# The joint of two layers worked in token halves

### Which function is being tuned?

```python
def rmsnorm(x, g):
    xf = x.astype(jnp.float32)
    y = xf * lax.rsqrt(jnp.mean(xf * xf, axis=-1, keepdims=True) + EPS) * g.astype(jnp.float32)
...
def modulate(h, shift, scale):
    return h * (1 + scale) + shift
...
def swiglu(h, w_gate_up, w_down):
    gt, up = jnp.split(h @ w_gate_up, 2, axis=-1)
    return (jax.nn.silu(gt) * up) @ w_down
...
        x = x + g2 * channel_mixer(hx, layer, ...)        # layer 0, latent tokens
        xc = xc + cg2 * channel_mixer(hc, layer, ...)     # layer 0, context tokens
...
        px = modulate(rmsnorm(x, norm1_g[layer]), sh1, sc1) @ w_in[layer]          # layer 1
        pc = modulate(rmsnorm(xc, norm1_g[layer]), csh1, csc1) @ w_in[layer]
...
# columns of w_in: q, k, v, o (512 each), g (16 gates), f (Fourier, 256), cu and cg (convolution, 256 each)
```

### Which lines change?

The down products of layer 0 go to half banks: latent tiles in banks 0 to 3, context tiles in banks 4 to 7. In the first and in the last unit the latent halves come first. The residual, the squares, the sum, the root, the reciprocal and the tiles of layer 1's first norm are done for the latent half and then for the context half. The stream and the outputs of layer 1 begin with f, cu and cg, of which f0, f1, cu0 and cu1 are formed together in banks 2 to 5; g, which needs the context, follows, then one q head, then the gates gi and gf.

```diff
@@ stream @@
-            for name, i, at, w in IN_UNITS:
+            for name, i, at, w in IN_UNITS if layer == 0 else IN_UNITS[1:4] + IN_UNITS[:1] + IN_UNITS[4:]:
@@ proj_outputs @@
-            units = [("g", 0), ("f", 0), ("f", 1), ("gi", 0), ("gf", 0), ("cu", 0), ("cu", 1), ("cg", 0), ("cg", 1)]
-            units += [("q", h) for h in range(MH)] + [("k", h) for h in range(MH)]
+            if layer == 0:
+                units = [("g", 0), ("f", 0), ("f", 1), ("gi", 0), ("gf", 0), ("cu", 0), ("cu", 1), ("cg", 0), ("cg", 1)]
+                units += [("q", h) for h in range(MH)]
+            else:
+                units = [("f", 0), ("f", 1), ("cu", 0), ("cu", 1), ("cg", 0), ("cg", 1), ("g", 0)]
+                units += [("q", 0), ("gi", 0), ("gf", 0)] + [("q", h) for h in range(1, MH)]
+            units += [("k", h) for h in range(MH)]
...
+        TOGETHER = [3, 4]
+
+        def first_unit(layer):
+
+            return place["f" if layer else "g", layer, 0]
...
+        JOINT = {0: 4, 1: 5, 2: 6, 3: 7}
+
+        def down_part(m, p):
+
+            return bank[4 * (1 - p) + m // 2][:, m % 2 * CTX:(m % 2 + 1) * CTX]
...
+        def proj_bank(layer, n):
+
+            return bank[2 + n if layer else 2] if n < TOGETHER[layer] and (layer or n == 2) else bank[n % 2]
@@ TensorE @@
+            def joint_sum(p, tiles):
+
+                c = HALVES[p]
+                for k in tiles:
+                    pe.wait_ge(sq_ready[1][0], (1 - p) * KT + max(k + 1, 2))
+                    last = mm(bank[1 - p][:, c], ones, sq[:, k, c], start=k == 0, stop=k == KT - 1)
+                    if k == KT - 1:
+                        last.then_inc(ssq_done, 1)
@@ projections @@
                 for k in range(KT):
                     pe.wait_ge(h_ready[layer][0], k + 1)
-                    for n in range(3):
+                    for n in range(TOGETHER[layer]):
                         last = share(n, w[n], k)
                         if k == KT - 1:
                             last.then_inc(proj_mm[layer], 1)
-                for n in range(3, len(outputs_of[layer])):
+                    if layer and k == 1:
+                        joint_sum(0, range(6, KT))
+                for n in range(TOGETHER[layer], len(outputs_of[layer])):
...
-                    pe.wait_ge(proj_ready[layer], n - 1)
+                    if layer and n < 6:
+                        pe.wait_ge(root_ready, norm_no(1, 0) + n - 4)
+                    else:
+                        pe.wait_ge(proj_ready[layer], n - 1)
...
                     for k in range(KT):
+                        if layer and kind == "g":
+                            pe.wait_ge(h_ready[1][0], KT + k + 1)
                         last = share(n, w, k)
@@ down products, all units but the last @@
-                        for m in range(KT) if i else [4, 5, 6, 7, 0, 1, 2, 3]:
-                            if i == 0 and m % 2 == 0:
-                                pe.wait_ge(act0_ready, NHT - 2 if m >= 4 else NHT - 1 + m // 2)
-                            last = exact(bank[m][:, :], [v[:, j, m * P:(m + 1) * P] for v in w],
-                                         [v[:, i % 4, :] for v in a0], i == 0, False)
+                        for m, p in [(m, p) for m in range(KT) for p in (0, 1)] if i else [(m, p) for p in (0, 1) for m in range(KT)]:
+                            if i == 0 and m % 4 == 0:
+                                pe.wait_ge(act0_ready, NHT - 2 if p == 0 else NHT - 1 + m // 4)
+                            last = exact(down_part(m, p), [v[:, j, m * P:(m + 1) * P] for v in w],
+                                         [v[:, i % 4, HALVES[p]] for v in a0], i == 0 and m % 2 == 0, False)
@@ the last down unit @@
-                for m in range(KT):
-                    for i in range(NHT - 2, NHT):
-                        last = exact(bank[m][:, :], [t[:, i % 2, m * P:(m + 1) * P] for t in w],
-                                     [t[:, i % 4, :] for t in a0], False, i == NHT - 1)
-                    last.then_inc(down0_mm, 1)
-                    if m == KT - 2:
-                        norm_sum(1, 0, range(KT - 3))
-                norm_sum(1, 0, range(KT - 3, KT))
+                for p in (1, 0):
+                    c = HALVES[p]
+                    for m in range(KT):
+                        for i in range(NHT - 2, NHT):
+                            last = exact(down_part(m, p), [t[:, i % 2, m * P:(m + 1) * P] for t in w],
+                                         [t[:, i % 4, c] for t in a0], False, i == NHT - 1 and m % 2 == 1)
+                        last.then_inc(down0_mm, 1)
+                        if p == 0 and m == 3:
+                            joint_sum(1, range(KT))
+                joint_sum(0, range(6))
@@ ScalarE @@
+            def joint_norm():
...
+                def tiles(p, after):
+                    c = HALVES[p]
+                    sc.wait_ge(ssq_done, norm_no(1, 0) + 1 - p)
+                    act_fn(rstd[:, c], bank[1 - p][:, c], ACT.Sqrt, bias=eps, scale=1.0 / D).then_inc(root_ready, 1)
+                    for k in range(KT):
+                        sc.wait_ge(xr_ready[1][0], (1 - p) * KT + k + 1)
+                        act_fn(hH[:, k, c], hpre[:, k % 2, c], ACT.Identity,
+                               bias=mod[:, 1, k, p:p + 1]).then_inc(hh_ready[1][0], 1)
+                        after(k)
+
+                def after_latent(k):
+                    if k in JOINT:
+                        square(0, JOINT[k])
+                    if k == 5:
+                        high_to(first_unit(1) + 3)
+
+                warm(ACT.Sqrt)
+                for m in range(KT):
+                    square(1, m)
+                for m in range(4):
+                    square(0, m)
+                tiles(1, after_latent)
+                tiles(0, lambda k: None)
@@ VectorE @@
+            def joint_norm():
...
+                def tiles(p, after):
+                    c = HALVES[p]
+                    dve.wait_ge(root_ready, norm_no(1, 0) + 1 - p)
+                    link(V.reciprocal(rstd[:, c], rstd[:, c]))
+                    for k in range(KT):
+                        if k >= 2:
+                            low(p, k - 2)
+                            dve.wait_ge(h_ready[1][0], (1 - p) * KT + k - 1)
+                        V.scalar_tensor_tensor(hpre[:, k % 2, c], xT[:, k, c], amp[:, 1, 0, k, p:p + 1], rstd[:, c],
+                                               ALU.mult, ALU.mult).then_inc(xr_ready[1][0], 1)
+                        after(k)
+                    low(p, KT - 2)
+                    low(p, KT - 1)
+
+                def after_latent(k):
+                    if k in JOINT:
+                        residual_half(0, JOINT[k])
+
+                for m in range(KT):
+                    residual_half(1, m)
+                low_to(first_unit(1) + 2)
+                for m in range(4):
+                    residual_half(0, m)
+                dve.wait_ge(amp_ready[1][0], 1)
+                tiles(1, after_latent)
+                low_to(first_unit(1) + 3)
+                tiles(0, lambda k: None)
...
-                n0 = place["g", layer, 0]
-                low_to(n0 + SPL + 1)
+                n0 = first_unit(layer)
+                low_to(n0 + SPL + 1 + layer)
                 gates(layer)
                 low_to(n0 + SPL + 3)
                 convolution(layer)
```

More of the change, by code:

```diff
@@ L502, in consumed @@
                 n = i - 2 * GU
-                return down0_mm, 2 * (n + 1) if n < DN - 1 else NHT - 2 + KT
+                return down0_mm, 2 * (n + 1) if n < DN - 1 else NHT - 2 + 2 * KT
             return proj_mm[layer], max(m + 1 for m, (kind, j) in enumerate(outputs_of[layer]) if unit_of(kind, j) == (name, i))
@@ L511, in build @@
         LATER = {1: 5, 3: 6, 6: 7}
+        JOINT = {0: 4, 1: 5, 2: 6, 3: 7}
+        def down_part(m, p):
+            return bank[4 * (1 - p) + m // 2][:, m % 2 * CTX:(m % 2 + 1) * CTX]
         def norm_no(layer, i):
-            return {(0, 0): 1, (0, 1): 2, (1, 0): 4, (1, 1): 5}[layer, i]
+            return {(0, 0): 1, (0, 1): 2, (1, 0): 4, (1, 1): 6}[layer, i]
         def half_count(p, m):
@@ L527, in sum_bank @@
             return bank[7] if layer == 0 and i == 0 else bank[0]
-        def proj_bank(n):
-            return bank[2] if n == 2 else bank[n % 2]
+        def proj_bank(layer, n):
+            return bank[2 + n if layer else 2] if n < TOGETHER[layer] and (layer or n == 2) else bank[n % 2]
         def head_bank(h):
@@ L655, in share @@
                         tok = slice(i[1] * P, (i[1] + 1) * P)
-                        return exact(proj_bank(n)[:, 0:256], [t[:, k, tok] for t in (hH, hL)], [t[:, k, :] for t in w],
+                        return exact(proj_bank(layer, n)[:, 0:256], [t[:, k, tok] for t in (hH, hL)], [t[:, k, :] for t in w],
                                      k == 0, k == KT - 1)
@@ L659, in share @@
                     j = (i % 2) * P
```

(60 more changed lines are left out.)

### Where does the old version spend its time?

The page is one execution under the profiler, slowest core; times in us unless marked ns, Lnnn a source line. Parts: engine busy times, 40 slices in busy tenths (PEclk is TensorE's granted clock), DMA queues, the critical chain, the costliest instruction groups (busy, mean ns, idle before and its releaser), DMA issues.

```text
span 1732.2 us, 22044 instructions
## 1 busy us (share of the span) xinstructions
PE 1668.1 (96%) x8407; PEld 1339.3 (77%) x8407; DVE 1150.5 (66%) x1250; ACT 906.4 (52%) x885; POOL 0.2 (0%) x4
## 2 busy tenths in 40 slices
PE   5999999999999999798989999999999999999998
PEld 2688658988888887688578888888888888888886
DVE  3784455622223333793458889898988989898887
ACT  3523533422222223634347677676767767676775
POOL 0000000000000000000000000000000000000000
PEclk9999999999999999899999999999999999999999
DMA  9526483333322223143837989797998979799894
GB/s 352 165 85 218 146 307 109 96 97 98 97 98 91 81 84 97 49 147 121 312 126 254 336 303 388 283 383 290 387 370 301 388 285 383 289 388 369 302 388 165
DMA packets 212966, 399.64 MB, mean 231 GB/s; under 512 B 8064, under 2 KB 80040, under 8 KB 212904
## 3 DMA queue, kind: packets, MB, share of 16 engines
q1 hardware_dynamic: 212464, 398.61, 64.5%
q10 hardware_dynamic: 440, 0.15, 0.0%
HBM read 397.69 MB, written 1.05 MB: 230 GB/s over the span
## 4 chain that ended last, share of the span: by engine, by line
PE 92%; DVE 3%; ACT 2%; DMA 1%; issue 1%; ACTq 0%; DVEq 0%
PE bank L1024 19%; PE bank L598 12%; PE bank L599 12%; PE bank L600 12%; PE bank L1077 10%; PE bank L1028 9%; PE bank L1083 5%; PE bank L623 2%; PE bank L752 2%; PE bank L973 1%; PE bank L735 1%; PE bank L998 1%; DMA raw<-in_w_in_dram 1%; PE bank L979 1%; DVE wL L1483 1%
## 5 line engine op out<-in xcount | busy, mean ns | idle before, releaser
L1939 DVE TENSOR_TENSOR wL<-raw,wH 128x2048 fp32r<-128x2048 f32 x262 | 594.1, 2287 | 85.8 <-ACT wH L1406 85.5
L1406 ACT ACTIVATE wH<-raw 128x2048 fp32r<-128x2048 f32 x262 | 500.5, 1917 | 149.8 <-PE bank L1028 77.2
L1024 PE MATMUL bank<-wH,hTeH 128*128 128x512 f32 x704 | 281.2, 399 | 0.5 <-DVE hTeL L1898 0.5
L1024 PE MATMUL bank<-wH,hTeL 128*128 128x512 f32 x704 | 278.1, 395 | 0.0
L1483 DVE TENSOR_TENSOR wL<-raw,wH 128x2048 fp32r<-128x2048 f32 (+1 forms) x67 | 151.1, 2257 | 189.8 <-ACT wH L1129 189.6
L598 PE MATMUL bank<-hH,wH 128*128 128x512 f32 (+1 forms) x624 | 232.9, 373 | 15.9 <-DVE wL L1483 8.9
L599 PE MATMUL bank<-hL,wH 128*128 128x512 f32 (+1 forms) x624 | 231.8, 371 | 0.0
L600 PE MATMUL bank<-hH,wL 128*128 128x512 f32 (+1 forms) x624 | 231.7, 371 | 0.0
L1129 ACT ACTIVATE wH<-raw 128x2048 fp32r<-128x2048 f32 (+1 forms) x67 | 126.2, 1883 | 139.8 <-PE bank L600 127.7
L1028 PE MATMUL bank<-wL,hTeH 128*128 128x512 f32 x704 | 193.0, 396 | 0.0
L1028 PEld LDWEIGHTS bank<-wL,hTeH 128*128 128x128 f32 x704 | 132.2, 188 | 32.1 <-DVE wL L1939 0.2
(11 more groups left out here) (253 smaller groups left out, 2089.8 us busy)
## 6 DMA issues: line engine op xcount, KB each, us to landing
raw<-in_moe_w_gate_up_dram SPq DMA_DIRECT2D x160, 1024.0 KB
raw<-in_moe_w_down_dram SPq DMA_DIRECT2D x88, 1024.0 KB
raw<-in_w_mod_dram SPq DMA_DIRECT2D x48, 1024.0 KB
raw<-in_w_in_dram SPq DMA_DIRECT2D x22, 1024.0 KB
raw<-in_ffn_w_gate_up_dram SPq DMA_DIRECT2D x44, 512.0 KB
raw<-in_moe_w_gate_up_dram SPq DMA_DIRECT2D x32, 512.0 KB
raw<-in_ffn_w_down_dram SPq DMA_DIRECT2D x11, 1024.0 KB
raw<-in_w_out_dram SPq DMA_DIRECT2D x8, 1024.0 KB
```

The source lines that it names most:

```text
L1024: mm(o, hTe[m][:, k, :], w[:, i, :], start=k == 0 and m == 0, stop=False)
L1406: act_fn(wH[:, half, :], raw[:, n % RAW, :], ACT.Copy).then_inc(high_ready, 1)
L1939: V.tensor_tensor(wL[:, half, :], raw[:, n % RAW, :], f(wH[:, half, :]), ALU.subtract).then_inc(unit_ready, 1)
```

### How fast was the old version?

| what | value |
|---|---|
| median of 3 runs | 1736.54 us (1736.14 to 1739.67) |
| the profiled execution | 1734.12 us |
| its span | 1732.2 us |
| TensorE busy | 1668.1 us (96%) |
| VectorE busy | 1150.5 us (66%) |
| ScalarE busy | 906.4 us (52%) |
| granted TensorE clock, mean | 0.987 |
| share of TensorE in the chain that ended last | 92% |

### What did the forecast say?

TensorE was taken as the late engine, waiting for VectorE: 9 us gained at the joint and 15 us lost behind it gave +6 us, a forecast of 1742.5 us, range 1735 to 1749 us.

### Did it help?

New time over old: 1.0035, so close to no change.

The changed kernel takes 1742.66 us (median of 18 runs, 1741.41 to 1746.75) against 1736.65 us of the kernel before in the same rounds (1733.96 to 1740.39). The ratio is 1.0035, 95% interval [1.0027, 1.0043]: slower by 6 us.

A forecast was written before the change was run, and what follows sets the result against it.

The forecast's parts named there:

- The joint itself: Between layer 0's down products and layer 1: first projection at about 694.5 us instead of 703.5, gap about 2 us.
- The half-width products: TensorE products of 256 columns: should cost nothing extra; a q head of 24 such products takes 2.80 us.
- ScalarE was forecast to hold TensorE ahead of g: Product g waits until ScalarE has evacuated the first cg, about 718.5 us: TensorE idle of 7 us.
- gf was forecast to reach the gate arithmetic: On VectorE: gf, put behind g and a q head, arrives at about 730 us, where it did at 721.5.
- TensorE was forecast to wait some 13 us for the weight unit q1: q1's split behind the gates ends near 745 us; TensorE waits some 13 us, against 2.93 us before.
- The split of k0: Inside VectorE's convolution: lets k begin at about 753 us instead of 748, 5 us late.
- the two idle gaps: On TensorE: idle brings a lower clock; two gaps instead of one add about 1 us.
- The way to the other side: ScalarE frees banks, gf comes 8 us sooner, joint's gain mostly stays: about 1730 us; faster by over 0.2% given 0.17.

### Why was the prediction right, and where its terms were off?

The measured outcome, 6 us slower, has one main cause: after the change VectorE stands idle for 11.9 us until the gate row gf arrives, 9.9 us later than before. What stands behind the gate arithmetic in VectorE's fixed order is then 7.7 us late (one weight split of 2.2 us now stands ahead of it instead of behind). So TensorE waits 12.9 us for the split of the weight unit q1, the third and fourth q heads, and the k heads begin 7.0 us late. With nine convolution taps and two weight splits put into that idle time, and the programs of TensorE and ScalarE unchanged, the kernel took 1732.1 us instead of 1742.7 us.

- **The joint itself was forecast to gain 9 us.** It gained 8.4 us: counted from the start of the last down unit the first projected product of layer 1 came after 16.8 us instead of 25.2 us. A gap of about 2 us was forecast there; none was left.
- **The half-width products were forecast to cost nothing.** The down products, now 1056 of 256 columns instead of 528 of 512, took no longer: the first of them began at 566.0 us before and 569.6 us after (3.6 us later, for reasons that lie in layer 0's first part), and TensorE freed the slot at the start of the last down unit at 678.29 and 681.85 us, also 3.6 us later.
- **ScalarE was forecast to hold TensorE ahead of g for 7 us.** It held it 5.8 us. This size was off by 1.2 us.
- **gf was forecast to reach the gate arithmetic some 8.5 us later.** It came 9.9 us later, counted from the same mark. The 1.4 us more are as much as g lost to the lower clock behind the first wait (7.0 us where 24 such products took 5.6 us elsewhere). That this delay passes through at full size was shown by forming g ahead of cg, with no q head ahead of the gate rows: the gates began 5.1 us sooner than in the changed kernel, so did the third q head, and the time was 1737.2 us instead of 1742.7 us.
- **TensorE was forecast to wait some 13 us for the weight unit q1, whose split stands behind the gates.** It waited 12.9 us. The place of that split is only where the chain comes to light: with the split alone moved ahead of the gates TensorE waited 12.8 us at the next unit, k0, and the time stayed, 1743.3 us. With k0's split moved as well the wait came up at the end of the convolution, 8.6 us long. At the convolution's normalisation its trace was 3.1 us ahead of the changed kernel's, but the median was 1743.9 us, and why the 3.1 us didn't reach it is open. VectorE's whole row of gates, taps and splits is late, not one item of it.
- **The split of k0, the first two k heads, was forecast to make the k heads 5 us late, and the two idle gaps to cost about 1 us of clock.** Together that is 6 us; the k heads were 7.0 us late in the trace, and the medians differ by 6.0 us. The size that was off is the clock's. Behind the wait of 12.9 us the granted clock was 0.69 between 750 and 760 us, a mean over 1.2 and 2.4 GHz, and the two q heads took 8.4 us instead of 5.6. But most of these 2.8 us passed while the split of k0 was still under way: it ended at 757.74 us, and the k head began at 758.57 us, behind the q heads. With only q1's split moved, a k head began 0.14 us behind the end of k0's split (755.31 and 755.45 us). So at full clock the k head here could have begun at about 757.9 us, 0.7 us sooner and still 6.3 us late. By this estimate the forecast mechanism at k0 holds, and its 5 us became 6.3 because gf was 1.4 us later than forecast; the clock cost 1.4 us at g and 0.7 us behind the second wait, 2.1 us on the path and not 1. No run separates the two.
- **The way to the other side** was that gf might come 8 us sooner than reckoned, for about 1730 us. Forming g sooner brought gf 5.1 us of that and 5.4 us of time, 1737.2 us; at that rate 8 us would have led to about 1734 us, an estimate, and not to 1730 us. It was VectorE's order, not the arrival of gf, that led below the kernel before.

The Trainium skill, "Perfetto Trace Analysis", section "Tensor Engine Instruction (MATMUL, LD_WEIGHTS)", says that VectorE's and ScalarE's queues are strictly in order. The runs agree: the convolution's inputs had been evacuated by 722.7 us (the second cg, `sigc`), and with the gates first in the program VectorE still did nothing from 723.0 to 734.9 us.

### What carries over to other kernels?

When an output is moved to a later place in the producing engine's order, look at who consumes it: in an engine with a fixed order all that stands behind the consumer moves with it. Here moving the gates behind the convolution's inputs on TensorE called for the same move on VectorE, and without it the 8.4 us gained at the joint turned into 7.0 us of loss. A wait that kept its length when its releaser was moved (12.9 us at q1, 12.8 us at k0) was here the end of a chain, and its start was found at the idle time of the engine that was waited for (11.9 us of VectorE, ahead of the gates).

### What did the runs show that was not expected?

- An idle time can be paid twice. Behind the wait of 12.9 us two q heads took 8.4 us instead of 5.6, and behind the wait of 5.8 us g took 7.0 us instead of 5.6. What of it reached the time is less, as TensorE would have waited for VectorE in part of it anyway.
- The granted clock differed between profiles in stretches that the change doesn't touch: 0.83 or 1.00 between 60 and 80 us. The profiles with 1.00 there reached the mark at 678.29 and 678.51 us, those with 0.83 at 680.59 to 681.85 us. It was as low as 0.66 between 920 and 930 us in the changed kernel, where it was 1.00 before, and the same stretch of work took some 2.6 us longer. Two single profiles of this kernel must be compared from a mark just ahead of the changed part.
